# One encoder layer on one core: q, k and output transfers merged, last recurrence stores moved, waits placed per product

## The chip, the cores and the metric

One core of a Trainium2 chip runs the whole program. The metric is the device time in microseconds. The kernel before took 2325.09 us, the median of 3 runs (2324.87 to 2328.51).

## The reference

One encoder layer (model width 1024) is applied to two sequences with the same weights, one of 512 tokens (A below) and one of 1024 (B). What is computed:

```
xn = rms_norm(x);  q, k, v, u, g_attn, g_ssm = split(xn @ w_in)      # 16 q heads, 4 kv heads, head_dim 64
q, k = rope(rms_norm(q)), rope(rms_norm(k))
attn = softmax(q k^T / 8) v @ w_attn_proj                            # bidirectional, 4 q heads to each kv head
y = gelu(bidirectional complex recurrence of u, 32 groups of 16 channels, + D*u)
ssm = (y @ w_glu_a) * sigmoid(y @ w_glu_b)
x = x + (sigmoid(g_attn)*attn + sigmoid(g_ssm)*ssm) @ w_out
x = x + square(relu(rms_norm(x) @ w_ff1)) @ w_ff2
```

## The kernel before

The 1536 tokens are three blocks of 512: block 0 is sequence A, blocks 1 and 2 are B. Float32 products are made of three products of high and low parts (L65 to L67). The work is written in four stages, each with one hand-ordered program for each engine: `project`, `gates_and_states`, `attention`, `tail`. SyncE (SP in the profile) issues nearly all transfers, each engine in the order of its program, so what stands behind a transfer or a wait on SP comes later.

**Projection** (`project`, up to about 280 us). 32 column tiles of w_in, tiles 0 to 9 being q and k, are multiplied block by block. One step is one tile by one block: 24 matmuls of 512 columns, and in the q and k part two more for the per-head mean of squares (L1010, L1011). Each of the 30 q and k steps then goes through a chain on the other engines: VectorE (DVE) scales the product out of PSUM (L924), ScalarE (ACT) squares it, DVE normalises it into `qn` (L886), SP swaps odd and even rows by two transfers into `sw` (L577), DVE multiplies by the sine table (L894) and adds (L897), ACT makes the float16 high part `r_hi` (L673), DVE the low part `r_lo` (L875), and SP stores both, 128 rows (two heads) by 512 tokens of float16 each, to `roped` (L582, L584). `r_hi`, `r_lo`, `qn` and `sw` have two buffers each, so ACT waits at L673 and DVE at L875 for the store of two steps ago. DVE waits for the swap at L893, in its own order, and it is also DVE that makes the low half of each weight tile (L801), which TensorE needs six steps of DVE's count later. Each weight tile is 512 KB, loaded once in three steps.

**Gates and states** (`gates_and_states`, to about 628 us). Gate tiles, and the recurrence in 8 batches of 4 groups. Here SP issues eight stores whose destination's outermost dimension has 8 entries (L1182), and near the end the first loads for attention: keys of A for head 0 (`load_first_keys`, L177), queries of the first three units (L202 to L204), keys of A for heads 1 to 3, the value tiles, and low keys (L182).

**Attention** (`attention`, to about 980 us). A unit is one of 4 q heads in turn of one kv head, over a block of 512 queries: 16 units for A with 4 key tiles each, 32 for B with 8. In each unit TensorE multiplies for each key tile `k1` by `q1` (L2095) and `k2` by `q2` (L2096), computes raw scores of the unit two ahead for its row maxima (L2064), and the value products of the steps behind. `q1` holds high and low query parts in its upper and lower 64 rows, `k1` the high keys twice, `k2` the low keys and a row of ones, `q2` the high query and the negated maxima. SP does the following for unit u, in this order: put the maxima of u+2 into `q2` (`place_max`, L208, after DVE's reductions L1971), wait for u's scores, load the query of u+4 into the freed slot (`load_q`, L202 to L204), with every second unit store a pair of heads (`store`, L1808), and beside that, in A alone, `beside`: stores of the recurrence's last batch (iterations 0 and 2; L296), high keys of B (iteration 1), low keys of B (iteration 2), weight loads (iteration 3). In B's first block `last_stage` loads the first inputs of the tail (L274), first waiting for the stores that they read.

TensorE waits at the start of every unit, ahead of all its products, for its maxima, its own query, and the query of two units ahead (L2080 to L2085).

**Tail** (`tail`, the rest): output projections, merge, and the MLP. It stores attention's last pair (L2504), and waits for all attention stores before it loads block 1's inputs.

```
def load_q(self, sp, roped, kv, head, blk):          # L198
    hi, lo = roped[0][head][:, tok], roped[1][head][:, tok]
    sp.dma_start(self.q1[kv][0:HEAD], hi)
    sp.dma_start(self.q1[kv][HEAD:P], lo)
    sp.dma_start(self.q2[kv][0:HEAD], hi)
```

Of the kernel before, what the change touches and what calls it, by code (L numbers as in the profile page):

```python
# [26 lines left out]
F16 = mybir.dt.float16  # L27
BF16 = mybir.dt.bfloat16

P = 128  # L30
D_MODEL = 1024
D_FF = 4096
HEAD = 64
# [3 lines left out]
BLK = 512  # L37
# [96 lines left out]
class Middle:  # L134
# [39 lines left out]
    def load_first_keys(self, sp, roped, landed, tok, h0, h1):  # L174

        for rows in (0, HEAD):
            sp.dma_start(self.k1[rows:rows + HEAD, h0:h1, tok],  # L177
                         roped[0, NQ + h0:NQ + h1, :, tok].rearrange("h d n -> d h n")
                         ).then_inc(landed, 16)

    def load_low_keys(self, sp, roped, n, tok, h0, h1):
        sp.dma_start(self.k2[0:HEAD, h0:h1, tok],  # L182
                     roped[1, NQ + h0:NQ + h1, :, tok].rearrange("h d n -> d h n")).then_inc(self.k_in[n], 16)

# [179 lines left out]
def project(nc, block, st, sh, twice, x_t, w_in, gain, ones_d, qk_gain, head_mean_d, tables_d, lam_d, step_d, b_d, c_d, d_d,  # L364
# [11 lines left out]
    with ExitStack() as ctx:  # L376
# [142 lines left out]
        def _(sp):  # L519
# [38 lines left out]
            def place(i, k):  # L558

                t = k + 6 if k < 0 else k  # L560
                head = 4 * i + (2 * (t // NBLK) - (4 if k < 0 else 0))
                return bass.ds(head * HEAD, P), cols(t % NBLK)

            rows_of = lambda l: roped[l].rearrange("h d n -> (h d) n")

            def pair(i, behind, own):
                for r in range(6):
# [11 lines left out]
                    if has(i, k, behind, own):  # L579
                        rows, tok = place(i, k)  # L580
# [475 lines left out]
def gates_and_states(nc, block, st, sh, mid, ps, w_in, proj, mix, roped, lag_d, bw_d, done):  # L1056
# [12 lines left out]
    with ExitStack() as ctx:  # L1069
# [493 lines left out]
        def _(pe):  # L1563
# [76 lines left out]
            def first_unit():  # L1640

                pe.wait_ge(mid.k_head_in, 32)
                pe.wait_ge(resp_ready, BATCHES)
                first_max(0)

            def first_max(u_):
                pe.wait_ge(mid.q_in[u_], 48)
                for j in range(4):
# [9 lines left out]
            outputs(Batch(None, BATCHES - 1), range(BATCH // 2))  # L1658
            pe.wait_ge(mid.k_first_in[0], 32)
            first_max(1)  # L1660
# [12 lines left out]
def attention(nc, block, st, mid, fore, ps, proj, roped, mix_y, mix, mix_t, w_tail):  # L1673
# [7 lines left out]
    with ExitStack() as ctx:  # L1681
# [121 lines left out]
        def _(sp):  # L1803
            def store(pair, t, head, blk):

                sp.wait_ge(moved, pair + 2)
                for half in range(2):
                    sp.dma_start(mix[head + NKV * half][:, bass.ds(blk * BLK, BLK)],  # L1808
                                 o[t][half * HEAD:(half + 1) * HEAD]).then_inc(stored[t], 16)

# [16 lines left out]

            def last_stage(g, kv):

                if g == 0 and kv == 0:  # L1830
                    sp.wait_ge(pv_done, QKP + B.s0)
                    sp.wait_ge(v_turned, 6)
                    sp.wait_ge(st.y, 16 * 2 * CHUNK * (GROUPS // BATCH) + 16)
                    for s in range(2):
                        sp.wait_ge(stored[s], 32 * (NQ // 4))
                if g == 0 or kv < 2:
                    fore.load_first(sp, mix_t, kv if g == 0 else 4 + kv)
# [74 lines left out]
        def _(act):  # L1912
# [10 lines left out]
            def move(pair, t, before):  # L1923

                act.wait_ge(turned, pair + 3)
                if not isinstance(before, int) or before:
                    act.wait_ge(stored[t], 32 * before)
                act.activation(o[t][:], ps[:, O_BANK + 1], ACT.Copy, scale=mid.v_unscale[:, t:t + 1]).then_inc(moved, 1)
# [123 lines left out]
        def _(pe):  # L2052
# [16 lines left out]
            for n, sq in enumerate(SEQS):  # L2069
# [3 lines left out]
                def iteration(it, last):  # L2073
                    for kv in range(NKV):
# [4 lines left out]

                        pe.wait_ge(nmax_in[kv], n_of(kv) * 16)  # L2080
                        pe.wait_ge(q_in[kv], n_of(kv) * 48)
                        if sq_ahead is not sq and sq_ahead:
                            pe.wait_ge(k_first_in[1], 32 * NKV)
                        if sq_ahead:
                            pe.wait_ge(q_in[s_ahead], n_of(kv + 2) * 48)  # L2085
                        for kt in range(sq.n):
# [3 lines left out]
                            if sq is A and isinstance(it, int) and it == 0 and kv == 0 and kt < 2:  # L2090
# [148 lines left out]
def tail(nc, block, st, fore, twice, ps, mix, proj, x1_d, normed_d, quart_d, x_t, w_tail, gain, ones_d, y_t,  # L2239
# [6 lines left out]
    with ExitStack() as ctx, ExitStack() as merge_ctx:  # L2246
# [235 lines left out]
        def _(sp):  # L2482
# [16 lines left out]
            def last_store():  # L2499

                sp.wait_ge(fore.moved, LAST_PAIR + 2)
                sp.dma_start(ones[:], ones_d).then_inc(const_in, 16)
                for half in range(2):
                    sp.dma_start(mix[0:8].rearrange("t p n -> (t p) n").rearrange("(h d) n -> h d n", d=HEAD)  # L2504
                                 [NQ - 1 - NKV * (1 - half)][:, TOK - BLK:TOK],
                                 fore.o[t_last][half * HEAD:(half + 1) * HEAD]).then_inc(st.attention[t_last], 16)

# [87 lines left out]
            for b in range(NBLK):  # L2595
# [25 lines left out]
                if b < LAST:  # L2621
                    for s in range(2):
                        sp.wait_ge(st.attention[s], 32 * (NQ * NBLK // 4))
                    mix_chunk(b + 1, 0)
# [86 lines left out]
        def _(act):  # L2711
# [48 lines left out]
            for b in range(NBLK):  # L2760
                if b == 0:
                    act.preload_act_table(ACT.Sigmoid)
                for m in range(KD):
                    s, mm = m % 2, b * KD + m
                    if mm == 1:
                        act.wait_ge(fore.turned, LAST_PAIR + 3)
                        act.wait_ge(st.attention[t_last], 32 * (LAST_PAIR // 2))
                        act.activation(fore.o[t_last], ps[:, LAST_BANK], ACT.Copy,
# [592 lines left out]
```

## Time and profile before

| | us |
|---|---|
| median of 3 runs | 2325.09 |
| profiled execution, its own time | 2325.24 |
| its span in the trace | 2323.5 |
| TensorE busy (PE) | 2287.0 (98%) |
| VectorE (DVE), ScalarE (ACT), GpSimd (POOL) busy | 1809.7, 1192.4, 1339.1 |

All times are from the span's start. The granted TensorE clock is full speed (1.00) throughout. "SPq" rows are transfers as SP issues them: the duration in such a row is the issue, not the transfer; "us to landing" is from the issue to the completion. The DMA share is the mean busy share of 16 DMA engines.

### The profile page before, as it was taken

Reading aid. Unit: us, or ns where it says so; the run is one execution under the profiler, and the core shown is the slowest. Engines: PE = TensorE matmul, PEld = TensorE weight load, DVE = VectorE, ACT = ScalarE, POOL = GpSimd, SP = SyncE. Lnnn points to the kernel's source line nnn. Section 1 sums busy time; section 2 is a strip of 40 time slices with the busy share of each in tenths; the row PEclk is TensorE's granted clock in tenths of the full one; section 3 lists DMA queues with packets and bytes.
Section 4 is the critical chain, followed back from the end, with each engine's and each line's share of the span. In section 5 each row is a group of like instructions: output and inputs, shape, how many; then the busy total and the mean of one; then the engine's idle time right before and its main releaser. Section 6 shows DMA issues by size and latency. Waiting matters only on the chain.

```text
span 2323.5 us, 43966 instructions
## 1 busy us (share of the span) xinstructions
PE 2287.0 (98%) x14871; PEld 2000.0 (86%) x14871; DVE 1809.7 (78%) x2613; ACT 1192.4 (51%) x1980; POOL 1339.1 (58%) x1113
## 2 busy tenths in 40 slices
PE   8999999999989999999999999999999999999999
PEld 6888888888756666688888889999999999999999
DVE  6888578989878777867676698888888967777776
ACT  7556121121367777844444456555557465555563
POOL 0002864646457777744444446777777877667765
PEclk9999999999999999999999999999999999999999
DMA  5333344443333121165566654333333532222222
GB/s 195 114 125 119 116 122 110 116 123 108 109 89 101 47 60 37 39 205 177 185 201 200 212 176 136 97 97 97 97 98 106 191 128 73 73 73 73 73 73 91
DMA packets 173145, 271.01 MB, mean 117 GB/s; under 512 B 36529, under 2 KB 91057, under 8 KB 172849
## 3 DMA queue, kind: packets, MB, share of 16 engines
q1 hardware_dynamic: 172400, 268.62, 37.2%
q8 instruction: 90, 1.47, 0.3%
q14 instruction: 79, 0.64, 0.1%
q10 hardware_dynamic: 576, 0.27, 0.0%
HBM read 201.13 MB, written 57.67 MB: 111 GB/s over the span
## 4 chain that ended last, share of the span: by engine, by line
PE 89%; DVE 3%; SPq 3%; DMA 2%; ACT 2%; issue 1%; POOL 1%; ACTq 0%; DVEq 0%; POOLq 0%
PE banks L65 9%; PE banks L67 9%; PE banks L66 9%; PE banks L3237 6%; PE banks L3239 6%; PE banks L3240 6%; PE banks L3213 6%; PE banks L3215 6%; PE banks L3216 6%; PE p_acc L65 3%; PE p_acc L66 3%; PE p_acc L67 3%; PE banks L2095 3%; PE banks L2096 3%; PE banks L2064 2%; PE banks L2043 1%
## 5 line engine op out<-in xcount | busy, mean ns | idle before, releaser
L2707 POOL TENSOR_TENSOR t_wlo<-f_sums,t_whi 128x512 fp32r<-128x512 f32 x256 | 360.4, 1410 | 156.7 <-ACT t_whi L2738 156.7
L2995 DVE TENSOR_TENSOR f_x<-banks,f_x 128x384 f32<-128x384 f32 x448 | 245.1, 553 | 94.8 <-PE banks L3240 94.4
L1892 POOL TENSOR_TENSOR a_plo<-a_p 128x512 f16<-128x512 f32 x236 | 248.0, 1059 | 101.4 <-ACT a_p L1938 96.9
L2693 POOL TENSOR_TENSOR t_wlo<-t_wraw,t_whi 128x1024 fp32r<-128x1024 f32 x67 | 164.6, 2457 | 218.8 <-ACT t_whi L2723 218.8
L1938 ACT ACTIVATE a_p<-banks,s_scales 128x512 f32<-128x512 f32 x320 | 248.4, 778 | 82.2 <-PE banks L2096 56.9
L2738 ACT ACTIVATE t_whi<-f_sums 128x512 fp32r<-128x512 f32 x256 | 161.7, 632 | 230.9 <-PE banks L3240 147.1
L3213 PE MATMUL banks<-block,t_whi 128*128 128x384 f32 x720 | 241.7, 336 | 2.6 <-ACT stage L2852 1.5
L3216 PE MATMUL banks<-block,t_wlo 128*128 128x384 f32 x720 | 240.6, 334 | 0.0
L3215 PE MATMUL banks<-block,t_whi 128*128 128x384 f32 x704 | 235.3, 334 | 0.0
L1971 DVE TENSOR_REDUCE stage<-banks 128x1 f16<-128x1024 f32 (+1 forms) x184 | 191.0, 1058 | 43.9 <-PE banks L2064 42.9
L3237 PE MATMUL banks<-block,t_whi 128*128 128x384 f32 x608 | 203.4, 334 | 1.8 <-DVE f_x L2995 1.8
L3240 PE MATMUL banks<-block,t_wlo 128*128 128x384 f32 x608 | 203.1, 334 | 0.0
L3239 PE MATMUL banks<-block,t_whi 128*128 128x384 f32 x572 | 191.1, 334 | 0.0
L2723 ACT ACTIVATE t_whi<-t_wraw 128x1024 fp32r<-128x1024 f32 x71 | 75.4, 1061 | 209.5 <-PE banks L67 206.8
L2707 POOL TENSOR_TENSOR t_wlo<-a_quotient,t_whi 128x512 fp32r<-128x512 f32 x96 | 145.8, 1520 | 64.2 <-ACT t_whi L2738 64.2
L2707 POOL TENSOR_TENSOR t_wlo<-t_wraw,t_whi 128x512 fp32r<-128x512 f32 x96 | 148.9, 1551 | 43.3 <-ACT t_whi L2738 43.3
L65 PE MATMUL p_acc<-block,w_hi 128*128 128x512 f32 x384 | 152.4, 397 | 9.7 <-DVE block L808 9.7
L1310 ACT ACTIVATE s_gate<-banks 128x512 f32<-128x512 f32 x48 | 28.8, 600 | 248.4 <-PE banks L67 144.7
L65 PE MATMUL banks<-block,w_hi 128*128 128x512 f32 x384 | 151.8, 395 | 0.3 <-ACT s_gate L1310 0.3
L65 PE MATMUL banks<-block,t_whi 128*128 128x512 f32 x384 | 150.5, 392 | 0.4 <-DVE t_x L3092 0.3
L66 PE MATMUL p_acc<-block,w_hi 128*128 128x512 f32 x384 | 150.6, 392 | 0.0
L67 PE MATMUL p_acc<-block,w_lo 128*128 128x512 f32 x384 | 150.5, 392 | 0.0
(428 smaller groups left out, 6840.0 us busy)
## 6 DMA issues: line engine op xcount, KB each, us to landing
t_wraw<-w_tail_t SPq DMA_DIRECT2D x136, 512.0 KB, 4.0
a_quotient<-w_tail_t SPq DMA_DIRECT2D x64, 512.0 KB, 3.8
w_raw<-w_in_t SPq DMA_DIRECT2D x31, 512.0 KB, 3.8
proj_scratch<-s_gate SPq DMA_DIRECT2D x48, 256.0 KB, 2.1
t_graw<-proj_scratch SPq DMA_DIRECT2D x24, 512.0 KB, 3.7
block<-roped_scratch SPq DMA_DIRECT2D x146, 64.0 KB, 2.2
p_sw<-p_qn SPq DMA_DIRECT2D x60, 128.0 KB, 2.1
mix_scratch<-a_quotient SPq DMA_DIRECT2D x48, 128.0 KB, 2.4
```

The lines of the kernel that those rows point to most:

```text
L65: pe.matmul(out, whi, xhi, start=start, stop=False)
L66: pe.matmul(out, whi, xlo, start=False, stop=False)
L67: return pe.matmul(out, wlo, xhi, start=False, stop=stop)
L1892: pool.tensor_tensor(p_lo[s][:], p32[s][:], p_hi[s], ALU.subtract).then_inc(plo_pool, 1)
L1938: act.activation(p32[kt % QKP][:], ps[:, ST_BANK + kt % 2], ACT.Exp, bias=mid.p_top, scale=mid.score_scale).then_inc(exp_done, 1)
L2707: pool.tensor_tensor(weights_of(t, ring_lo[t % 4]), source(t), f32(weights_of(t, ring_hi[t % 4])), ALU.subtract).then_inc(lo_pool.sem, 1)
L3213: pe.matmul(out, ring_hi[s][:, k], x_hi, start=fresh and k == 0, stop=False, skip_group_check=True)
L3215: pe.matmul(out, ring_hi[s][:, k], x_lo, start=False, stop=False, skip_group_check=True)
L3216: mm = pe.matmul(out, ring_lo[s][:, k], x_hi, start=False, stop=last, skip_group_check=True)
L3237: pe.matmul(out, ring_hi[s][:, k], x_hi, start=d in (0, 1, 5) and r == 0, stop=False, skip_group_check=True)
L3239: pe.matmul(out, ring_hi[s][:, k], x_lo, start=False, stop=False, skip_group_check=True)
L3240: mm = pe.matmul(out, ring_lo[s][:, k], x_hi, start=False, stop=r == 1, skip_group_check=True)
```

## The change

- The scratch `roped` changes its layout from (high or low, head, 64, tokens) to (head, high or low, 64, tokens). `load_q` loads `q1` in one transfer of 128 rows in place of two of 64; three transfers become two.
- The stores of `r_hi` and `r_lo` stay two for each step, of the same sizes, but their destination now is a block of (2 heads, 64, 512) in place of 128 adjacent rows.
- `load_first_keys` fills both halves of `k1` in one transfer for each head, from a source that repeats one head's keys (2 copies, 64, tokens), in place of two transfers over all heads asked for.
- `store` in attention and the last store in the tail write both heads of a pair in one transfer, destination (2, 64, 512), in place of two.
- The stores of the recurrence's last batch move from A's iterations 0 and 2 to iterations 0 and 3 of B's first block; `last_stage`'s six loads move from there to iteration 0 of B's second block.
- TensorE waits for its maxima ahead of the first `k2` product, and for the query two units ahead at the first `max_part`, no longer at the unit's start.

```
     def load_first_keys(self, sp, roped, landed, tok, h0, h1):
-        for rows in (0, HEAD):
-            sp.dma_start(self.k1[rows:rows + HEAD, h0:h1, tok],
-                         roped[0, NQ + h0:NQ + h1, :, tok].rearrange("h d n -> d h n")
+        for h in range(h0, h1):
+            sp.dma_start(self.k1[:, h, tok],
+                         roped[NQ + h, 0, :, tok].unsqueeze(0).broadcast_to([2, HEAD, tok.stop - tok.start])
                          ).then_inc(landed, 16)
...
     def load_q(self, sp, roped, kv, head, blk):
-        hi, lo = roped[0][head][:, tok], roped[1][head][:, tok]
-        sp.dma_start(self.q1[kv][0:HEAD], hi).then_inc(self.q_in[kv], 16)
-        sp.dma_start(self.q1[kv][HEAD:P], lo).then_inc(self.q_in[kv], 16)
-        sp.dma_start(self.q2[kv][0:HEAD], hi).then_inc(self.q_in[kv], 16)
+        both = roped[head].rearrange("t d n -> (t d) n")
+        sp.dma_start(self.q1[kv], both[:, tok]).then_inc(self.q_in[kv], 16)
+        sp.dma_start(self.q2[kv][0:HEAD], both[0:HEAD, tok]).then_inc(self.q_in[kv], 16)
...
-                        sp.dma_start(rows_of(0)[rows, tok], r_hi[:, k % 2]).then_inc(hi_out[k % 2], 16)
+                        sp.dma_start(roped[heads, 0, :, tok], r_hi[:, k % 2]).then_inc(hi_out[k % 2], 16)
...
-                        sp.dma_start(rows_of(1)[rows, tok], r_lo[:, k % 2]).then_inc(lo_out[k % 2], 16)
+                        sp.dma_start(roped[heads, 1, :, tok], r_lo[:, k % 2]).then_inc(lo_out[k % 2], 16)
...
             def store(pair, t, head, blk):
-                for half in range(2):
-                    sp.dma_start(mix[head + NKV * half][:, bass.ds(blk * BLK, BLK)],
-                                 o[t][half * HEAD:(half + 1) * HEAD]).then_inc(stored[t], 16)
+                sp.dma_start(mix[bass.ds(head, 2, NKV), :, bass.ds(blk * BLK, BLK)],
+                             o[t][:]).then_inc(stored[t], 16)
...
             def beside(g, kv):
-                if g % 2 == 0:
-                    store_outputs(sp, mix_y, last_y, slice(GROUPS - BATCH, GROUPS), st.y, (2 * g + kv,))
...
+            def outputs_out(g, kv):
+                if g in (0, 3):
+                    store_outputs(sp, mix_y, last_y, slice(GROUPS - BATCH, GROUPS), st.y, (kv + (4 if g else 0),))
...
                             elif bi == 0 and isinstance(g, int):
-                                last_stage(g, kv)
+                                outputs_out(g, kv)
+                            elif bi == 1 and isinstance(g, int) and g == 0:
+                                last_stage(kv)
...
-                        pe.wait_ge(nmax_in[kv], n_of(kv) * 16)
-                        pe.wait_ge(q_in[kv], n_of(kv) * 48)
+                        pe.wait_ge(q_in[kv], n_of(kv) * 32)
...
-                        if sq_ahead:
-                            pe.wait_ge(q_in[s_ahead], n_of(kv + 2) * 48)
...
                             pe.matmul(out, k1[:, kv, keys], q1[kv][:], start=True, stop=False)
+                            if kt == 0:
+                                pe.wait_ge(nmax_in[kv], n_of(kv) * 16)
                             pe.matmul(out, k2[:, kv, keys], q2[kv][:], start=False,
...
                             if sq_ahead:
+                                if kt == 0:
+                                    pe.wait_ge(q_in[s_ahead], n_of(kv + 2) * 32)
                                 for part in range(sq_ahead.n // sq.n):
...
-    roped = nc.dram_tensor("roped_scratch", [2, NQ + NKV, HEAD, TOK], F16).ap()
+    roped = nc.dram_tensor("roped_scratch", [NQ + NKV, 2, HEAD, TOK], F16).ap()
```

## Rows read from the trace of the kernel before

**Rows 1.** The page: span, and busy time by engine.

```profile
span 2323.5 us, 43966 instructions
...
PE 2287.0 (98%) x14871; PEld 2000.0 (86%) x14871; DVE 1809.7 (78%) x2613; ACT 1192.4 (51%) x1980; POOL 1339.1 (58%) x1113
```

**Rows 2.** Waits, all engines, 600 to 820 us: us in total, times, longest.

```profile
PE banks L2095 <- DMA block<-roped_scratch: 13.3, 12, 2.0
```

**Rows 3.** Timeline of PE, 640 to 722 us: start, duration, [idle before].

```profile
640.38 0.38 PE L2095 MATMUL banks<-block 128*128 128x512 f16 x1 [1.22 <-DMA block<-roped_scratch]
...
652.67 0.39 PE L2095 MATMUL banks<-block 128*128 128x512 f16 x1 [1.97 <-DMA block<-roped_scratch]
...
700.45 0.38 PE L2095 MATMUL banks<-block 128*128 128x512 f16 x1 [1.69 <-DMA block<-roped_scratch]
```

**Rows 4.** Timeline of SP, 640 to 664 us: start and duration of issues.

```profile
644.28 1.05 SPq L296 DMA_DIRECT2D mix_scratch<-stage  x2
...
658.18 0.53 SPq L208 DMA_DIRECT2D block<-stage  x1
658.75 0.60 SPq L202 DMA_DIRECT2D block<-roped_scratch  x1
...
660.03 0.60 SPq L204 DMA_DIRECT2D block<-roped_scratch  x1
660.95 1.79 SPq L1808 DMA_DIRECT2D mix_scratch<-a_quotient  x2
662.79 1.24 SPq L177 DMA_DIRECT2D block<-roped_scratch  x2
```

**Rows 5.** Transfers, whole span: count, KB each, median us to landing.

```profile
block<-roped_scratch SPq DMA_DIRECT2D x146, 64.0 KB, 2.2
...
mix_scratch<-a_quotient SPq DMA_DIRECT2D x48, 128.0 KB, 2.4
...
roped_scratch<-p_r_hi SPq DMA_DIRECT2D x30, 128.0 KB, 1.9
...
block<-roped_scratch SPq DMA_DIRECT2D x12, 128.0 KB, 2.6
```

**Rows 6.** SP 302 to 304 us; L1182 over the whole span.

```profile
302.63 0.35 SPq L1226 DMA_DIRECT2D w_raw<-w_in_t  x1
...
L1182 SPq DMA_DIRECT2D inputs_scratch<-s_lag_rows x8: 591/602/783, 303.5 to 308.2; - x8
```

**Rows 7.** Windows: busy us (count) by engine; last three: PE clock, DMA share, GB/s.

```profile
308.00:309.00 1.00, 1.00 (x10) 0.92 (x10) 0.81 (x1) 0.00 (x0) 0.00 (x0) 1.00 0.52 151
309.00:310.00 1.00, 1.00 (x11) 0.81 (x9) 0.96 (x2) 0.00 (x0) 0.00 (x0) 1.00 0.52 152
```

**Rows 8.** Windows again: a swap and a store of roped; such a store; a weight load.

```profile
155.00:157.00 2.00, 2.00 (x10) 1.65 (x9) 1.97 (x4) 0.81 (x2) 0.00 (x0) 1.00 0.59 229
157.50:158.40 0.90, 0.90 (x5) 0.74 (x4) 0.25 (x1) 0.90 (x2) 0.00 (x0) 1.00 0.68 242
172.20:174.40 2.20, 2.20 (x12) 1.80 (x10) 2.06 (x5) 0.63 (x1) 0.00 (x0) 1.00 0.83 216
```

**Rows 9.** Stores of the high parts: issue ns min/median/max, first and last start.

```profile
L582 SPq DMA_DIRECT2D roped_scratch<-p_r_hi x30: 332/440/1096, 65.5 to 232.9; - x30
```

**Rows 10.** Timeline of PE: starts of three steps' products; then DVE at L801.

```profile
67.36 0.40 PE L65 MATMUL p_acc<-block,w_hi 128*128 128x512 f32 x1
...
73.31 0.40 PE L65 MATMUL p_acc<-block,w_hi 128*128 128x512 f32 x1
...
162.50 0.40 PE L65 MATMUL p_acc<-block,w_hi 128*128 128x512 f32 x1
...
147.14 1.22 DVE L801 TENSOR_TENSOR w_lo<-w_raw,w_hi 128x1024 fp32r<-128x1024 f32 x1 [0.26 <-ACT w_hi L614]
```

**Rows 11.** Timeline of PE: raw scores of unit 1, before attention.

```profile
624.93 1.03 PE L1653 MATMUL banks<-block 128*128 128x512 f16 x4
```

**Rows 12.** Window in sequence B (columns as in rows 7).

```profile
720.00:790.00 70.00, 70.00 (x1027) 47.36 (x1026) 55.83 (x69) 55.60 (x75) 55.70 (x55) 1.00 0.27 73
```

More of the change, by code:

```diff
@@ L182, in load_low_keys @@
         sp.dma_start(self.k2[0:HEAD, h0:h1, tok],
-                     roped[1, NQ + h0:NQ + h1, :, tok].rearrange("h d n -> d h n")).then_inc(self.k_in[n], 16)
+                     roped[NQ + h0:NQ + h1, 1, :, tok].rearrange("h d n -> d h n")).then_inc(self.k_in[n], 16)
     def load_v(self, sp, proj, n, tok):
@@ L561, in place @@
                 head = 4 * i + (2 * (t // NBLK) - (4 if k < 0 else 0))
-                return bass.ds(head * HEAD, P), cols(t % NBLK)
-            rows_of = lambda l: roped[l].rearrange("h d n -> (h d) n")
+                return bass.ds(head, 2), cols(t % NBLK)
             def pair(i, behind, own):
@@ L579, in pair @@
                     if has(i, k, behind, own):
-                        rows, tok = place(i, k)
+                        heads, tok = place(i, k)
                         sp.wait_ge(hi_ready, 6 * i + (k + 1))
-                        sp.dma_start(rows_of(0)[rows, tok], r_hi[:, k % 2]).then_inc(hi_out[k % 2], 16)
+                        sp.dma_start(roped[heads, 0, :, tok], r_hi[:, k % 2]).then_inc(hi_out[k % 2], 16)
                         sp.wait_ge(lo_ready, 6 * i + (k + 1))
-                        sp.dma_start(rows_of(1)[rows, tok], r_lo[:, k % 2]).then_inc(lo_out[k % 2], 16)
+                        sp.dma_start(roped[heads, 1, :, tok], r_lo[:, k % 2]).then_inc(lo_out[k % 2], 16)
                 if behind and not own:
@@ L1640, in first_unit @@
             def first_unit():
-                pe.wait_ge(mid.k_head_in, 32)
+                pe.wait_ge(mid.k_head_in, 16)
                 pe.wait_ge(resp_ready, BATCHES)
@@ L1646, in first_max @@
             def first_max(u_):
-                pe.wait_ge(mid.q_in[u_], 48)
+                pe.wait_ge(mid.q_in[u_], 32)
                 for j in range(4):
@@ L1658, in _ @@
             outputs(Batch(None, BATCHES - 1), range(BATCH // 2))
-            pe.wait_ge(mid.k_first_in[0], 32)
+            pe.wait_ge(mid.k_first_in[0], 16 * (NKV - 1))
             first_max(1)
@@ L1826, in beside, with last_stage @@
                     fore.load_w(sp, w_tail, kv)
-            def last_stage(g, kv):
-                if g == 0 and kv == 0:
+            def outputs_out(g, kv):
+                if g in (0, 3):
+                    store_outputs(sp, mix_y, last_y, slice(GROUPS - BATCH, GROUPS), st.y, (kv + (4 if g else 0),))
+            def last_stage(kv):
+                if kv == 0:
                     sp.wait_ge(pv_done, QKP + B.s0)
@@ L1834, in last_stage @@
                     for s in range(2):
-                        sp.wait_ge(stored[s], 32 * (NQ // 4))
-                if g == 0 or kv < 2:
-                    fore.load_first(sp, mix_t, kv if g == 0 else 4 + kv)
+                        sp.wait_ge(stored[s], 16 * (NQ // 4))
+                for c in (kv, 4 + kv)[:2 if kv < 2 else 1]:
+                    fore.load_first(sp, mix_t, c)
             for sq in SEQS:
@@ L1926, in move @@
                 if not isinstance(before, int) or before:
-                    act.wait_ge(stored[t], 32 * before)
+                    act.wait_ge(stored[t], 16 * before)
                 act.activation(o[t][:], ps[:, O_BANK + 1], ACT.Copy, scale=mid.v_unscale[:, t:t + 1]).then_inc(moved, 1)
@@ L2078, in iteration @@
                         n_of = lambda k: it + (sq.u0 // 4 + 1 + (1 if k >= NKV else 0))
-                        pe.wait_ge(nmax_in[kv], n_of(kv) * 16)
-                        pe.wait_ge(q_in[kv], n_of(kv) * 48)
+                        pe.wait_ge(q_in[kv], n_of(kv) * 32)
                         if sq_ahead is not sq and sq_ahead:
-                            pe.wait_ge(k_first_in[1], 32 * NKV)
-                        if sq_ahead:
-                            pe.wait_ge(q_in[s_ahead], n_of(kv + 2) * 48)
+                            pe.wait_ge(k_first_in[1], 16 * NKV)
                         for kt in range(sq.n):
@@ L2502, in last_store @@
                 sp.dma_start(ones[:], ones_d).then_inc(const_in, 16)
[L2503 to L2506, printed above, removed]
+                sp.dma_start(mix[0:8].rearrange("t p n -> (t p) n").rearrange("(h d) n -> h d n", d=HEAD)
+                             [bass.ds(NQ - 1 - NKV, 2, NKV), :, TOK - BLK:TOK],
+                             fore.o[t_last][:]).then_inc(st.attention[t_last], 16)
             def mix_chunk(b, c):
@@ L2622, in _ @@
                     for s in range(2):
-                        sp.wait_ge(st.attention[s], 32 * (NQ * NBLK // 4))
+                        sp.wait_ge(st.attention[s], 16 * (NQ * NBLK // 4))
                     mix_chunk(b + 1, 0)
@@ L2766, in _ @@
                         act.wait_ge(fore.turned, LAST_PAIR + 3)
-                        act.wait_ge(st.attention[t_last], 32 * (LAST_PAIR // 2))
+                        act.wait_ge(st.attention[t_last], 16 * (LAST_PAIR // 2))
                         act.activation(fore.o[t_last], ps[:, LAST_BANK], ACT.Copy,
```

## The prediction

> **What bounds the kernel now.** I read the page first. TensorE is busy 98% of a span of 2323.5 us [rows 1], at the full granted clock, so the whole program has 36 us in which it idles, and a change of transfers alone can win only from these. Next the waits: in sequence A's attention TensorE waits 13.3 us, in 12 pieces, for transfers out of `roped` [rows 2]. The timeline shows them as a gap ahead of a unit's first product [rows 3]; from 640.38 to 700.45 eleven units take 60.07 us, 5.46 each. The gap's cause is a chain. For the unit that starts at 652.67 the maxima are placed at 658.18, 5.5 us later; then SP issues three query transfers, until 660.63 [rows 4], and a 64 KB transfer lands 2.2 us after its issue [rows 5]. The query must be there two units after the start, so half of 5.5 + 0.6 + 1.9 + 2.2 = 10.2 us, 5.1, is the least a unit takes. SP adds to it where it also stores and loads keys: its row of issues from 658.18 to 664.03 is 5.9 us, full. In B, with 8 key tiles a unit, TensorE has no gap; 1027 matmuls in 70 us at about 122 for a unit make a unit 8.3 us [rows 12]. In the projection it has none either: a step is 73.31 - 67.36 = 5.95 us [rows 10]. So what a transfer costs elsewhere is hidden as long as it stays under its cover. The question is whether it does.
>
> **What the merging saves.** In A each unit loses one query issue (0.64 us), every second one a store issue, and the y stores leave (two issues, 1.05 us, in half of the units [rows 4]). The wait for the query ahead comes after the two products of the first key tile, 0.45 us later; the wait for maxima one product later, 0.2 us, inside that. Against it a 128 KB load lands in 2.6 us, 0.4 more than one of 64 KB [rows 5]. The chain becomes 10.2 - 0.64 + 0.4 - 0.45 = 9.5 us, 4.75 for a unit in place of 5.46: 0.7 us for each of some 13 units, **9 us** at most (the gaps are 13.3). This is the whole possible gain, if the transfers run as wide as now.
>
> **The moved steps.** The 16 y stores and six first loads go past SP's queue in B. There a unit lasts 8.3 us, and SP's issues fill under 4 of it [rows 4]; two y stores add 1.05, and two loads of 512 KB, 32.8 KB an engine each, are through in 4 us at a weight load's 16 GB/s, ahead of the next unit's query. They are needed in B's last iteration, over 90 us after their new place. The y stores' readers stand behind them in SP's order. Cost nothing; with that cover gone it would be one landing of a store, 2.4 us [rows 5].
>
> **How wide the new transfers are.** Four kinds now have a side whose outermost dimension is 2: both stores of `roped`, `load_first_keys`, and the stores of head pairs. The trace has no such transfer, but it has one of 8: L1182 stores 64 KB eight times from 128 partitions into a destination (8, 16, 128). SP issues them from 303.5 to 308.8, close behind a weight load [rows 6], and while the queue drains, in two windows of 1 us, the DMA share stands flat at 0.52 with 151 GB/s [rows 7]: half of the engines work, the rest have nothing. I read it so: a transfer is dealt out over its outermost dimension, 8 entries to 8 engines, and 2 entries will go to 2. The other end is 16 engines, as now. I take 2. It is the same form of access as L1182, and nothing else explains a flat half.
>
> The Trainium skill says the same in DMA: Bandwidth & Descriptors, Rules for kernel authors: the engines used are bounded by the outermost dimension, and a leading broadcast of c copies confines a transfer to c of them. The trace agrees (0.52 for 8). The same section also advises one 128-partition transfer in place of two for the halves, and by that rule alone the sum would be the 9 us gained.
>
> **What it costs in the projection.** An engine's rate, share and GB/s of a window taken together: 242 / (0.68 x 16) = 22.2 GB/s when only `roped` rows (1 KB) move, 24.3 with swaps, 16.3 for weights, and L1182's 512-byte rows 151 / 8 = 18.9 [rows 7, 8]. For each step the two engines now carry: two stores of 131 KB over two engines, 131.1 KB each at 22.2 = 5.9 us; a sixteenth of the swaps, 16.4 KB, 0.7 us; a sixteenth of a third of a weight tile, 10.9 KB, 0.7 us. Sum **7.3 us**. Steps now follow each other by (232.9 - 65.5) / 29 = 5.8 us [rows 9]. All of SP's transfers stand in one order behind the stores on these two engines, the swaps too, and DVE and ACT wait in their own order for swap and store, so the chain cannot go faster than 7.3: 29 x 1.5 = 43 us late at its end. TensorE feels this only when its cover is used up. The low weights that DVE ends at 148.36 are for the step six further in its count, which TensorE starts at 162.50 [rows 10]: 14 us. Its other waits on DVE are looser. So TensorE loses 43 - 14 = **29 us**, in gaps at the start of tiles from about 130 to 280 us. Bounds: at 24.3 GB/s for all, 158.4 KB take 6.5 us, 20 late, 6 lost; at 18.9, 8.4 us, 75 late, 61 lost. I take 22.2, the rate of just these stores.
>
> **What it costs in attention.** At the start: A's keys of heads 1 to 3 are three transfers of 65.5 KB an engine, 3.0 us each, ahead of unit 1's query. Issued from about 615, they end at about 626, and unit 1's raw scores, now at 624.93 [rows 11], need the query behind them, at about 628: 3 us, part of it beside idle time that is there anyway. I take **2**. In A's iteration 1 the two engines get four keys of B (131 KB each at 24: 5.5 us), two pair stores (5.9 us each at 22.2) and small shares: 22 + 12 + 2 = 36 us, in four units that take 22 now. The queries queue behind: 14 us lost. In the other 12 units the gain above is cut, since a store is often just ahead of a query: 0.4 x 12 = 5 us. Net **9** lost (bounds: nothing, if half of the queue is drained later, to 20 at 18.9 GB/s). In B a store occupies them 6 us of 16: hidden. In the tail one store: hidden or up to 2.
>
> Sum: 29 + 2 + 9 = **40 us**. The profiled execution took 2325.24, its span and 1.7 us around it, the median 2325.09, so both give 2365.
>
> **The rivals.**
> 1. *Two engines and 22.2 GB/s (forecast).* 2365, own range 2340 to 2395.
> 2. *The rule holds, but the projection's cover holds too.* A queue that is never empty may run at the best of these rates, 24.3; then 6 us are lost there, and attention decides: 2325 + 6 + 2 + 4 = 2337. For it: the runs of 1 KB rows now are short (8 an engine). Against it: L1182's, long ones, were slower. A tenth.
> 3. *As wide as now, a gain.* The encoding may split both sides alike, or the two entries be cut further. Then the 9 us show and 2316 results; 2311 if every gap went. This ends on the other side. Its place is the unit's start in A, and it decides if the stores of `roped` still land in about 1.9 us. Against it: the flat 0.52. One in ten.
> 4. *The merging does nothing.* The chain through maxima and landing stays as it was, since a gap only moves behind the first tile; or a small loss and gain cancel: 2325. 4 in 100.
>
> **Numbers.** A difference of 0.2% (4.7 us) is about what a measurement here tells from no change. Forecast 0.75, rival 2 0.10, rival 3 0.10, rival 4 0.05. The range takes 18.9 GB/s in part and rival 2, but leaves most of rival 3 out: 2326 to 2400. Faster 0.11, the same 0.05, slower 0.84.
>
> **What would show it.** Right: the stores of `roped` and pairs land in 4 to 9 us, not 1.9 and 2.4; TensorE waits in the projection, where it has none now, on weights of DVE, and DVE on the swap; the DMA share there falls flat toward an eighth between weight loads; in A gaps of 4 us and more at units of iteration 1, shorter ones elsewhere. Wrong: landings under 2.5 us (rival 3), or late stores without a TensorE gap before 280 us (rival 2).

## The result, and the profile after

| | before | after |
|---|---|---|
| median, us | 2325.89 (2324.87 to 2328.51, 4 runs) | 2372.52 (2370.20 to 2374.13, 4 runs) |
| profiled execution, span, us | 2325.24, 2323.5 | 2370.2, 2368.4 |
| mean granted clock of TensorE | 1.00 | 0.994 |

The ratio is 1.020, 95% interval 1.018 to 1.022: **slower by 46.6 us**. The forecast was 2365, 40 us slower, in a range of 2326 to 2400.

First the page after, its head and the row of busy time [rows 1 before].

```profile
span 2368.4 us, 43807 instructions
...
PE 2299.8 (97%) x14871; PEld 2002.2 (85%) x14871; DVE 1809.6 (76%) x2613; ACT 1191.7 (50%) x1980; POOL 1340.2 (57%) x1113
```

The work is the same (14871 matmuls), the idle time is not: 68.6 us of the span, where it was 36.5. The other 12.8 us are in the busy time itself, with the same count of matmuls; they come back below, with the clock.

Where does it come in? I compared the starts of the same products in both traces. Three lines serve as marks: the first product behind the projection, the first maxima of attention's units 0 and 1, and attention's score products. Before, by line (count, ns, first and last start):

```profile
L1604 PE MATMUL banks<-s_ident,s_gs x8: 270/272/273, 298.2 to 298.9; 128*128 128x128 f32 x8
L1653 PE MATMUL banks<-block x8: 379/379/406, 619.3 to 625.6; 128*128 128x512 f16 x8
L2095 PE MATMUL banks<-block x320: 376/380/390, 628.6 to 979.3; 128*128 128x512 f16 x160
```

After, three lines higher in the file for the first two, two for the last:

```profile
L1601 PE MATMUL banks<-s_ident,s_gs x8: 270/273/273, 314.6 to 315.4; 128*128 128x128 f32 x8
L1650 PE MATMUL banks<-block x8: 379/499/631, 635.1 to 645.7; 128*128 128x512 f16 x8
L2093 PE MATMUL banks<-block x320: 376/380/616, 649.8 to 1022.9; 128*128 128x512 f16 x160
```

The lateness is 314.6 - 298.2 = **16.4 us** behind the projection, 20.1 at the last raw score of unit 1 (3.7 in the start of attention), 43.6 at the last score product (**23.5** in attention) and 44.9 at the end of the span (1.3 in the tail). The forecast had 29, 2, 9 and nothing for these four.

**The projection.** Stores of the high parts [rows 9], one row by line:

```profile
L579 SPq DMA_DIRECT2D roped_scratch<-p_r_hi x30: 512/606/662, 66.0 to 257.6; - x30
```

A step now takes (257.6 - 66.0) / 29 = 6.6 us; it took 5.8. The DMA view of 165 to 175 us, in 40 slices of 0.25 us:

```profile
DMA  1285681111111119576899621174668931111111
GB/s 49 74 299 213 229 336 57 49 57 49 45 45 49 49 45 147 147 193 262 344 410 410 262 94 49 49 94 49 98 147 287 389 107 49 61 49 49 49 66 41
```

The floor of 49 GB/s at a share of one tenth stands between the bursts of weights and swaps (a digit holds only tenths; the window of 715 to 720 us below has 0.12, and two of 16 engines are 0.125). With two engines at work that is 24.5 GB/s each, and the 158.4 KB of a step at 24.5 take 6.5 us, close to the 6.6 of the step. The Trainium skill's page DMA: Bandwidth & Descriptors, section Rules for kernel authors, has a transfer confined to as many engines as its outermost dimension has entries; this flat share agrees.

What TensorE waits for, 60 to 300 us (total, times, longest), where it waited for nothing before:

```profile
PE p_mean L1007 <- ACT p_head_rs L688: 8.5, 5, 2.3
PE p_acc L65 <- issue: 4.1, 2, 2.7
```

These are seven gaps, each at the start of a weight tile. Five are put down to the mean of the norm, and for two no cause is named. The forecast expected the product on DVE's low weights, and it stands behind all seven. Here is one gap of each kind, with the step of DVE that makes the low weights:

```profile
201.04 0.47 PE L1007 MATMUL p_mean<-p_sq_hi,p_hmean 128*128 128x512 f32 x1 [1.65 <-ACT p_head_rs L688]
201.68 0.47 PE L65 MATMUL p_acc<-block,w_hi 128*128 128x512 f32 x1
...
200.35 1.23 DVE L798 TENSOR_TENSOR w_lo<-w_raw,w_hi 128x1024 fp32r<-128x1024 f32 x1 [0.25 <-ACT w_hi L611]
...
240.61 0.47 PE L65 MATMUL p_acc<-block,w_hi 128*128 128x512 f32 x1 [1.40 <-issue]
...
239.24 1.27 DVE L798 TENSOR_TENSOR w_lo<-w_raw,w_hi 128x1024 fp32r<-128x1024 f32 x1
```

DVE ends the low weights at 201.58 and 240.51, and the tile's first product starts at 201.68 and 240.61. In all seven gaps this product starts 0.1 to 0.24 us behind the end of the low weights. In five of them the mean product, which goes ahead of the tile, waited first, and its two matmuls ran while DVE was still at the low weights; the two waits overlap. The chain behind both is in the waits of DVE, same stretch and columns,

```profile
DVE p_sw L891 <- DMA p_sw<-p_qn: 39.2, 20, 3.3
```

and in those of ACT:

```profile
ACT p_r_hi L670 <- DVE p_qn L894: 95.1, 30, 6.0
```

DVE stands for the swap (4.0 us in 5 waits before), and ACT's cast to `r_hi` for DVE (60.5 us in 28 before). In ACT's order this cast stands ahead of the high weights, from which DVE makes the low ones, and of the factors `p_head_rs`.

**Attention.** Waits of TensorE, 640 to 770 us [rows 2]:

```profile
PE banks L2096 <- DMA block<-stage: 24.7, 6, 8.4
...
PE banks L2065 <- DMA block<-roped_scratch: 2.3, 3, 1.9
```

`block<-stage` is `place_max`, a transfer of 1 KB. The timeline of PE shows the two largest waits for it:

```profile
695.64 0.61 PE L2096 MATMUL banks<-block 128*128 128x512 f16 x1 [8.39 <-DMA block<-stage]
...
713.92 0.61 PE L2096 MATMUL banks<-block 128*128 128x512 f16 x1 [7.83 <-DMA block<-stage]
```

The DMA view of 684 to 700 us shows what else is under way (count, KB each, median us to landing):

```profile
DMA  1011011112383411111111124744111111111111
GB/s 41 20 26 46 36 51 51 51 51 53 67 294 108 156 51 51 51 51 51 51 51 51 51 54 113 238 136 139 51 51 51 51 51 51 51 51 51 51 51 46
...
block<-roped_scratch SPq DMA_DIRECT2D x1, 256.0 KB
block<-roped_scratch SPq DMA_DIRECT2D x2, 64.0 KB, 8.5
block<-stage SPq DMA_DIRECT2D x2, 1.0 KB, 11.8
```

1 KB lands 11.8 us after its issue (median of the whole kernel before: 1.9). I read this as a queue: it stands behind narrow stores and keys that drain at 51 GB/s, two engines of 25.5. With all of them wide (experiment 4) its median is 1.9 again. Windows of the same stretch add the clock (columns as in rows 7):

```profile
690.00:695.00 5.00, 0.00 (x0) 0.00 (x0) 0.00 (x0) 0.00 (x0) 0.00 (x0) 0.73 0.26 83
...
710.00:715.00 5.00, 1.07 (x6) 0.42 (x7) 0.00 (x0) 0.29 (x1) 0.00 (x0) 0.50 0.27 85
715.00:720.00 5.00, 5.00 (x48) 3.33 (x46) 2.24 (x4) 2.46 (x4) 1.04 (x1) 0.54 0.12 43
720.00:725.00 5.00, 5.00 (x79) 3.30 (x75) 4.08 (x8) 3.64 (x6) 3.52 (x4) 1.00 0.28 83
```

Behind a gap of 7.8 us TensorE runs 48 matmuls in 5 us at a granted clock of 0.54, near the lower of its two levels (1.2 GHz); at the full clock 79 go through. Such stretches are the part of the loss that stands in busy time.

### The profile page after: what moved, and what is told of

The parts are those of the page before. It is cut to its first block, busy times and chain, and to the rows that moved or that the text cites. A ratio compares the mean times of both kernels' runs of the same rounds, so it can differ in the third digit from the quotient of the medians.

```text
span 2368.4 us, 43807 instructions
## 1 busy us (share of the span) xinstructions
PE 2299.8 (97%) x14871; PEld 2002.2 (85%) x14871; DVE 1809.6 (76%) x2613; ACT 1191.7 (50%) x1980; POOL 1340.2 (57%) x1113
## 4 chain that ended last, share of the span: by engine, by line
PE 81%; DMA 7%; DVE 5%; issue 2%; ACT 2%; SPq 2%; POOL 0%; DVEq 0%; ACTq 0%
PE banks L65 9%; PE banks L66 9%; PE banks L67 9%; PE banks L3238 6%; PE banks L3240 6%; PE banks L3241 6%; PE banks L3214 6%; PE banks L3216 6%; PE banks L3217 6%; DMA p_sw<-p_qn 4%; PE banks L2065 3%; PE banks L2096 3%; PE banks L2093 3%; PE banks L2044 1%; PE banks L2048 1%
```

## The experiments

My theory was the forecast's: each narrow kind (two entries outermost) costs by the rate of two engines. Batch one (experiments 1 to 4) took each kind alone from before, and the change with all of them wide. Batches two (5, 6, 8 and 9) and three (7 and 10 to 12) took apart what was left. Differences are between medians of runs on one chip: before had 2326.41 (batch one), 2325.78 (two) and 2325.93 (three). The fences show the lines of each edit that matter, not all of it.

**1. Narrow stores of `roped` alone.** The layout of `roped` too, since the narrow side comes from it.

```diff
-                        sp.dma_start(rows_of(0)[rows, tok], r_hi[:, k % 2]).then_inc(hi_out[k % 2], 16)
+                        sp.dma_start(roped[rows, 0, :, tok], r_hi[:, k % 2]).then_inc(hi_out[k % 2], 16)
```

> The kernel before with one part of the change: roped in its new layout, its two stores a step with a destination of (2, 64, 512), every load from it in as many transfers as before. Width theory (a transfer is dealt out over its outermost dimension, 2 entries to 2 of 16 engines, and these two become the projection's bound): the stores follow each other by about 6.6 us in place of 5.8, attention begins 16 us later, nothing else moves: 2342, +16 us. Rival, the layout itself (rows of a head and its low part apart in memory are slow to write and read): also the 64 KB query loads take longer than 2.2 us, and attention loses too, more than 16 us in all. Rival, the order of SP's queue or TensorE's moved waits carry the loss: no difference, 2326.

Measured: 2342.92, ratio 1.0068 (1.0053 to 1.0084), **+16.5 us**: all of the change's 16.4. Its waits are the change's too, `p_sw` again 39.2 us in 20. Window 60 to 290 us, where before TensorE was busy for all 230:

```profile
60.00:290.00 230.00, 218.51 (x933) 176.01 (x932) 169.97 (x265) 106.66 (x165) 46.23 (x125) 0.99 0.34 114
```

**2. Narrow first keys alone.**

```diff
-        for rows in (0, HEAD):
-            sp.dma_start(self.k1[rows:rows + HEAD, h0:h1, tok],
-                         roped[0, NQ + h0:NQ + h1, :, tok].rearrange("h d n -> d h n")
+        for h in range(h0, h1):
+            sp.dma_start(self.k1[:, h, tok],
                         roped[0, NQ + h, :, tok].unsqueeze(0).broadcast_to([2, HEAD, tok.stop - tok.start])
```

> The kernel before, old layout, with one part: the high keys in one transfer for each head from a source of (2 copies, 64, n). Width theory: four of these (256 KB on two engines, about 5.1 us each at the 51 GB/s seen) fall into four units of sequence A, the maxima and queries behind them wait; with the pair stores still wide 4 x 5.1 = 20 us of queue fit nearly into the 22 us of these units, so the loss is small to middling: +4 to +12 us, with gaps of TensorE at units of iteration 1 and maxima landing in over 4 us. Layout theory: nothing, the layout is the old one. Order theory: nothing.

Measured: 2339.89, ratio 1.006 (1.0045 to 1.0076), **+13.5 us**, a little over the 12 expected. The start of attention has 3.2 us of it. The rest is in the main in iteration 1, where B's keys go two engines wide; the two long waits there are 5.0 and 5.5 us, and the longer is about what a key transfer, 131 KB for each of two engines, takes at 24.5 (5.3 us).

**3. Narrow pair stores alone**, in attention and in the tail.

```diff
-                for half in range(2):
-                    sp.dma_start(mix[head + NKV * half][:, bass.ds(blk * BLK, BLK)],
-                                 o[t][half * HEAD:(half + 1) * HEAD]).then_inc(stored[t], 16)
+                sp.dma_start(mix[bass.ds(head, 2, NKV), :, bass.ds(blk * BLK, BLK)],
+                             o[t][:]).then_inc(stored[t], 16)
```

> The kernel before, old layout, with one part: each pair of heads stored in one transfer with a destination of (2, 64, 512), in attention and in the tail. Width theory: 256 KB on two engines for 5.1 us, every second unit; in A (units of 5.5 us) the next unit's maxima and query are held up by about 1 us or not at all, and SP has an issue less, in B it is hidden: 0 to +5 us. Layout and order theories: 0 to -2 us, for the issue saved.

Measured: 2351.52, ratio 1.0109 (1.0094 to 1.0125), **+25.1 us: the expectation was five times too small**. The timeline of PE has one long gap for each store, in every second unit:

```profile
672.99 0.61 PE L2094 MATMUL banks<-block 128*128 128x512 f16 x1 [4.95 <-DMA block<-roped_scratch]
...
731.11 0.58 PE L2094 MATMUL banks<-block 128*128 128x512 f16 x1 [3.53 <-DMA block<-roped_scratch]
```

Four pairs of units lie between, 14.5 us each where two units took 10.9 [rows 3]: 3.6 us for a store. SP's timeline shows what I had overlooked:

```profile
687.60 0.60 SPq L204 DMA_DIRECT2D block<-roped_scratch  x1
692.20 0.61 SPq L1807 DMA_DIRECT2D mix_scratch<-a_quotient  x1
...
695.62 0.52 SPq L208 DMA_DIRECT2D block<-stage  x1
696.18 0.60 SPq L202 DMA_DIRECT2D block<-roped_scratch  x1
```

The store is next in SP's order behind the query, but it waits for `moved`, the output of ACT, from 688.2 to 692.2. So it goes out 4.0 us ahead of the next query, not a unit ahead of it, and occupies the two engines for 5.3 us (131 KB at 24.5) and more with what else is on them. The query waits for the rest.

**4. The change, all transfers wide.** Merged queries, moved outputs and moved waits stay; the three narrow kinds are written as pairs of wide transfers.

```diff
-                        sp.dma_start(roped[heads, 0, :, tok], r_hi[:, k % 2]).then_inc(hi_out[k % 2], 16)
+                        for half in range(2):
+                            sp.dma_start(roped[heads[half], 0, :, tok],
+                                         r_hi[half * HEAD:(half + 1) * HEAD, k % 2]).then_inc(hi_out[k % 2], 16)
```

> The changed kernel with each of its narrow transfers split again into two of 64 rows: the stores of roped (four a step now, two each for high and low), the high keys, the pair stores. The new layout, the merged query load, the moved y stores and first loads, and TensorE's moved waits stay. Width theory: all of the loss goes and the gain stays: 2317, between 2314 and 2324, no TensorE gap in the projection, gaps in A under 6 us in all. Layout theory: still over 2340. Order theory: still over 2335, with gaps in A or at the start of B.

Measured: 2317.12, ratio 0.9961 (0.9947 to 0.9974), **-9.3 us**, faster than both kernels. Its stores of `roped` (64 KB) land in 2.1 and 1.9 us, and TensorE's wait for queries in A is down from 13.3 us [rows 2] to 4.1:

```profile
PE banks L2070 <- DMA block<-roped_scratch: 4.1, 5, 1.8
```

The four sum up: 16.5 + 13.5 + 25.1 - 9.3 = 45.8, against 46.6 for the change.

**5. The waits alone**, at their new places, all else as before.

```diff
-                        pe.wait_ge(nmax_in[kv], n_of(kv) * 16)
...
-                        if sq_ahead:
-                            pe.wait_ge(q_in[s_ahead], n_of(kv + 2) * 48)
...
                             pe.matmul(out, k1[:, kv, keys], q1[kv][:], start=True, stop=False)
+                            if kt == 0:
+                                pe.wait_ge(nmax_in[kv], n_of(kv) * 16)
...
+                                if kt == 0:
+                                    pe.wait_ge(q_in[s_ahead], n_of(kv + 2) * 48)
```

> Before, with only TensorE's waits for the query ahead and for the maxima set behind the products of the first key tile; every transfer and its place as before. My working of the chain (half of 10.2 us for a unit, of which the later waits save 0.45) gives 0.2 us for each of some 13 units in A: -2 to -3 us, at most -5. Rival: the gap only moves behind the first tile, and nothing changes (0, within 1 us).

Measured: 2322.05, ratio 0.9981 (0.9972 to 0.999), **-3.7 us**. The gap does not only move: the wait for transfers falls from 13.3 to 7.3 us.

**6. All wide, the waits as before** (from experiment 4).

```diff
+                        pe.wait_ge(nmax_in[kv], n_of(kv) * 16)
                         pe.wait_ge(q_in[kv], n_of(kv) * 32)
...
+                        if sq_ahead:
+                            pe.wait_ge(q_in[s_ahead], n_of(kv + 2) * 32)
...
-                            if kt == 0:
-                                pe.wait_ge(nmax_in[kv], n_of(kv) * 16)
```

> The all-wide version (e4, -9.3 us against before) with TensorE's waits put back to the start of the unit. It keeps the merged query load and the moved y stores. If the later waits bring 0.2 us a unit, it comes out 2 to 3 us above e4, at 2319 to 2321. If the waits bring most of the -9 (rival), it is at 2323 to 2326; if they bring nothing, at 2317.

Measured: 2320.04, ratio 0.9973 (0.9963 to 0.9982), -5.7 us. So the waits bring 3.6 here too, and queries and outputs 5.7.

**7. The moved outputs alone**, with the six loads of `last_stage` moved as in the change.

```diff
-                if g % 2 == 0:
-                    store_outputs(sp, mix_y, last_y, slice(GROUPS - BATCH, GROUPS), st.y, (2 * g + kv,))
...
+            def outputs_out(g, kv):
+                if g in (0, 3):
+                    store_outputs(sp, mix_y, last_y, slice(GROUPS - BATCH, GROUPS), st.y, (kv + (4 if g else 0),))
```

> Before, with only the y stores and the first loads of the last stage moved into sequence B. I costed the move at nothing for B and as two issues (1.05 us) fewer in half of A's units. With the waits alone at -3.7, and all wide with the old waits at -5.7 (which has both the merged queries and this move): if the move takes a share of that, -1 to -3; if the merged queries have it all (rival), 0 within 1 us; if the loads disturb B (second rival), above 0.

Measured: 2324.75, ratio 0.9996 (0.9987 to 1.0005), -1.2 us, which can't be told from nothing. By difference the merged queries have some 4.5 of the 5.7 us.

**8. Narrow pair stores, one place later.** Before with the narrow stores of experiment 3 and the moves of experiment 7; the store now goes out behind the next unit's query.

```diff
-                            if kv == 2:
+                            if kv == 3:
                                 store(before, 0, g, blk)
-                            elif kv == 0 and not first_g:
+                            elif kv == 1 and not first_g:
                                 store(before, 1, g + (2 * NKV - 1), blk)
```

> Before with narrow pair stores, as e3, but the store is issued behind the next unit's query load and no longer ahead of it (and the y stores and first loads moved into B, as in the change, since they share the place). If e3's +25 us come from the query that queues behind a store on the same two engines, the store now has a unit or two of SP's order in front of the next query, less queueing: 0 to +6. If a narrow store costs by occupying two engines for 5.5 us out of 11, wherever it stands (rival), it stays at +18 to +26. Since a store is then issued about 1 us behind one query and 5 us ahead of the next, the whole 5.5 us could just fit; a rest of 0.5 us for each store would be +4.

Measured: 2334.61, ratio 1.0037 (1.0023 to 1.005), **+8.8 us**. Both theories missed: a rest of 9 us stays, twice what I allowed, and the other 16 of the 25 us go with the place (the moves beside it, alone, can't be told from nothing). SP's order now holds neither maxima nor queries for `moved`, but the two engines are as busy, and TensorE waits in A's units for 16.5 us where it waited 13.3:

```profile
PE banks L2099 <- DMA block<-roped_scratch: 16.5, 9, 3.4
```

**9. The high store narrow, the low one wide** (from before, with the layout of 1).

```diff
+                        sp.dma_start(roped[rows, 0, :, tok], r_hi[:, k % 2]).then_inc(hi_out[k % 2], 16)
...
+                        for half in range(2):
+                            sp.dma_start(roped[first + half, 1, :, tok],
+                                         r_lo[half * HEAD:(half + 1) * HEAD, k % 2]).then_inc(lo_out[k % 2], 16)
```

> Before with the layout of the change; the store of the high halves is narrow (two heads outermost, 131 KB on each of two engines), that of the low halves is two transfers of one head each, from 64 partitions, spread wide. The two engines then carry 65.5 x 2 / 2 + 8 + 16 + 11 = about 100 KB for each step in place of 158; at 24 KB a us 4.2 us, under the 5.8 of a step. If throughput of the two engines is what costs 16.5 us in e1, this is 0 to +2. If each narrow store costs by its latency in the chain of the step (store late, so DVE waits for the buffer and the swap behind it), it is about half of e1: +6 to +10.

Measured: 2325.54, ratio 0.9997 (0.9988 to 1.0006), **-0.2 us**. Window 60 to 290 us:

```profile
60.00:290.00 230.00, 230.00 (x1010) 189.25 (x1009) 180.72 (x280) 110.16 (x168) 61.67 (x161) 1.00 0.38 119
```

Here a narrow store in every step costs nothing: the two engines' load, about 100 KB or 4.2 us, is under the step of 5.8. The 16.5 us of experiment 1 are throughput, not the latency of a narrow store.

**10. All wide, the pair stores one place later** (4 with the whole edit of 8).

```diff
-                            if kv == 2:
+                            if kv == 3:
                                 store(before, 0, g, blk)
```

> The all-wide version (e4, -9.3) with the pair stores issued behind the next unit's query load. SP's wait for the moved output then no longer holds the next maxima and queries. TensorE still waits 4.1 us for query transfers in e4's attention; if this order removes some of them, -10 to -13 against before. Rival: in e4 the order costs nothing, since 64 KB stores on all engines are through in 2 us: the same as e4, within 1 us.

Measured: 2317.07, ratio 0.9961 (0.9947 to 0.9975): the same as experiment 4. With wide stores SP's order, and its wait for `moved`, cost nothing that can be seen; they cost only together with the narrow form.

**11. The change, with its pair stores one place later** (again the whole edit of 8).

```diff
-                            if kv == 2:
+                            if kv == 3:
                                 store(before, 0, g, blk)
```

> The change itself, with only the pair stores issued behind the next unit's query load. From before to e3 this order was worth 16 us of 25 (e9 against e3, where e9 also holds the moved outputs). If the same part is behind the pair stores in the change: 2372 - 16 = 2356. If in the change the maxima placed behind the narrow keys and queries are a cost of their own that the order does not touch (rival), 2362 to 2370.

Measured: 2358.79, ratio 1.0135 (1.0119 to 1.015), 32.9 us over before: of the 46.6, **13.7 go with the order alone**. TensorE still waits for maxima in the profiled execution (2365.71 us, the longest of four), 16.9 us where the change has 24.7.

**12. The change, its first keys wide again.**

```diff
-        for h in range(h0, h1):
-            sp.dma_start(self.k1[:, h, tok],
-                         roped[NQ + h, 0, :, tok].unsqueeze(0).broadcast_to([2, HEAD, tok.stop - tok.start])
+        for rows in (0, HEAD):
+            sp.dma_start(self.k1[rows:rows + HEAD, h0:h1, tok],
+                         roped[NQ + h0:NQ + h1, 0, :, tok].rearrange("h d n -> d h n")
```

> The change, with load_first_keys put back as two wide transfers for each call. If the parts add up in the change as they do from before (keys alone +13.5), 2372 - 13.5 = 2359. If keys and pair stores on the same two engines cost more together than apart, under 2357; if the later waits cover part of the keys' cost, 2360 to 2368.

Measured: 2357.69, ratio 1.0136 (1.012 to 1.0151), 31.8 over before and 14.8 under the change. Against the 13.5 that the keys cost alone, 1.3 us more are no more than these runs can tell: the parts add up, with at most a small cost of standing together.

## Why the prediction was right or wrong, step by step

- **How wide the transfers are.** Right, and shown: a flat 49 and 51 GB/s at a share of 0.12; wide forms of the same bytes take the whole loss away (4). The landings of 4 to 9 us that I named as a sign can't be read: the profile gives none for the narrow stores. The gaps came as named, 8.4 and 7.8 us in iteration 1 and at most 3.0 in A's other units. Rival 3, as wide as now, is refuted, and its price was right: 2316 forecast, 2317 where the transfers are wide. One transfer of 128 rows in place of two halves is not a gain by itself: it brought about 4.5 us for the queries and cost 25.1 for the pair stores, so the sum by that rule alone, 9 us gained, is refuted.
- **The projection, 29 us: path right, both terms off; 16.4.** Two errors partly cancelled. The rate was 24.5 GB/s for each engine, not 22.2; the step became 6.6 us in place of 7.3, and the lateness 24 us in place of 43. The cover was not 14 us but 8, and this was a misread row. I took 162.50 [rows 10] for the start of the step that needs the low weights ended at 148.36. That step, the first of its tile, is the one before:

```profile
138.72 0.40 PE L65 MATMUL p_acc<-block,w_hi 128*128 128x512 f32 x1
...
156.56 0.40 PE L65 MATMUL p_acc<-block,w_hi 128*128 128x512 f32 x1
```

  Tiles start every three steps, and the gaps of the trace after mark which: its tile that starts at 141.07 is the one that started at 138.72 before, so the next tile is at 156.56, not 162.50. The cover is 156.56 - 148.36 = 8.2 us, and 24 - 8 gives 16, close to the 16.4. "Its other waits on DVE are looser" left out ACT: the mean product, which waits for `p_head_rs`, ran out of cover at the same place. Why the windows of before gave a lower rate is not shown.
- **Rival 2** had the rate right (24.3) and its 6 us for the projection wrong, since it used the same cover of 14; with 8.2 it is 12.
- **Start of attention, 2 us: 3.7.** Same mechanism; part of it lay beside idle time, but less than I took off.
- **Attention, 9 us net: 23.5.** The mis-sized term. Its 14 us gross for iteration 1 hold keys and two pair stores; the keys alone cost 13.5, less 3.2 at the start, so 10 here, which fits in it. The step that failed is "a store is often just ahead of a query: 0.4 x 12 = 5 us". A store costs 3.6 us in every second unit, 25 in all. I had read SP's order but not SP's wait within it: the store waits for `moved`, which comes only some 4 us ahead of the next query. Experiments 8 and 11 show that the store's place in the order has 14 to 16 us. Experiment 10 shows that the wait costs nothing with wide stores, so it is the narrow form right ahead of a query that costs. The rest stays with narrow stores in either place.
- **The maxima** I had priced with the queries. The trace shows them as the transfer that lands last, though they are 1 KB. With the narrow transfers wide again (4) TensorE has no such wait, so this is no cost of its own, but another name on the wait. Behind its gaps the clock fell, which I had not counted.
- **What the merging saves, 9 us at most: 9.3**, of which the waits have 3.7 (forecast 3), the merged queries about 4.5 by difference. Rival 4 is refuted.
- **The moved steps, nothing: -1.2**, within what can't be told. B's cover held: from 800 to 1020 us TensorE is busy 219.84 of 220.
- **Tail, 0 to 2: 1.3.**

So the total, 46.6 for a forecast of 40 (44.9 in the profiled executions, where the parts were read), owes its closeness to luck: 12.6 us too much in the projection against 14.5 too little in attention, 1.7 in its start and 1.3 in the tail. What stays open: how the 9 us that are left in experiment 8 divide between load on the two engines and SP's fuller queue, and what the fallen clock alone costs: the busy time grew by 12.8 us, but no run has the gaps without it.

## What to carry to other kernels

Ahead of merging two transfers into one, write down both sides' outermost dimension: an issue saved on SP is worth tenths of a microsecond, and a transfer confined to two engines occupies them 5.3 us for 256 KB, with everything small queued behind it, maxima of 1 KB too. For a cover, find the very product that needs the data first, by the program's count, and read its start: one step too late made 14 us of 8 here. Then list the waits on every other engine too; for a queue, read what each issue itself waits for, since an issue's place in the order is not its time. The version to keep is experiment 4: merged query load, moved outputs and later waits, all other transfers wide, 0.39% faster than before.

## What the runs showed of the hardware that was not expected

- Two engines that drain stores with 1 KB rows or keys give a steady 24.5 to 25.5 GB/s each (49 and 51 together), more than the 22.2 and 18.9 that the short windows of before gave.
- Issuing a small transfer can itself become slow. In the change one issue of the 1 KB maxima took 3.67 us on SP, and the queries behind it were issued later; before, the longest of the 46 took 0.60. It did so only where keys and pair stores were both narrow: with the stores one place later (11) the longest was 1.81, and in experiments 2, 3 and 12, which have one of the two kinds, it was at most 0.71. By line, after (ns: least, median, most):

```profile
L207 SPq DMA_DIRECT2D block<-stage x46: 494/514/3672, 656.8 to 1010.8; - x46
```

- The granted clock fell to 0.50 and 0.54 around a gap of 7.8 us of TensorE, and was 1.00 in the window after; in the next 5 us this cost 31 of 79 matmuls, some 2 us. In sequence B, without gaps, the window from 800 to 1020 us has 1.00 throughout.
